# Eight conditioning blocks of a two-layer decoder trunk computed in the convolution parts of tiles 1 to 3 instead of the first feed-forward

**Trace summary.** How to read it: one execution, slowest core, us unless ns; L and a number is a source line. 1 busy time by engine, 2 the same in 40 slices (tenths; PEclk the granted TensorE clock), 3 DMA queues, 4 the chain that set the end, 5 groups by cost and what they waited for, 6 DMA issues and landing times.

```text
span 3649.0 us, 59770 instructions; the slowest of 8 cores (3626.0 to 3649.0 us)
## 1 busy us (share of the span) xinstructions
PE 3490.2 (96%) x22207; PEld 1760.2 (48%) x22207; DVE 1728.4 (47%) x3538; ACT 1492.6 (41%) x2634; POOL 808.2 (22%) x988
## 2 busy tenths in 40 slices
PE   5999999899999999999999999998999999999998
PEld 2545445544444455554445544455444444555443
DVE  3332226758586843323223222376677776432333
ACT  4221206656565653213213112266575756431222
POOL 1110110443434340101101101024252525200000
PEclk9999999999999999999999999999999999999999
DMA  8898995676666556868746667444858564554353
GB/s 157 151 138 151 145 153 148 175 227 216 209 215 190 169 129 128 137 104 136 130 83 126 125 125 143 89 144 126 258 183 245 183 197 141 131 100 87 57 123 86
DMA packets 139493, 543.83 MB, mean 149 GB/s; under 512 B 17712, under 2 KB 19408, under 8 KB 137168
## 3 DMA queue, kind: packets, MB, share of 16 engines
q0 software_dynamic: 54560, 230.81, 39.0%
q1 hardware_dynamic: 84656, 309.20, 26.0%
HBM read 717.43 MB, written 91.05 MB: 222 GB/s over the span
## 4 chain that ended last, share of the span: by engine, by line
PE 74%; DVE 9%; ACT 8%; DMA 5%; issue 4%; POOL 1%; DVEq 0%; SPq 0%; POOLq 0%; ACTq 0%
PE psum L515 74%; DMA ws<-ffn_w_gu 4%; ACT E L512 1%; ACT Rb L512 1%; DVE n_tmp L503 1%; ACT L512 1%; DVE E L503 1%; DVE MT L494 1%; ACT y_sq L512 1%; DVE sT L494 1%; DVE psum L494 1%; ACT psum L512 1%; ACT n_tmp L512 1%; DVE yg L503 1%; DVE yg L494 1%
## 5 line engine op out<-in xcount | busy, mean ns | idle before, releaser
L515 PE MATMUL psum<-P,ws 128*128 128x512 bf16 x5120 | 1152.8, 382 | 35.9 <-DMA ws<-ffn_w_gu 17.4
L515 PE MATMUL psum<-Q,ws 128*128 128x512 bf16 x5120 | 1144.3, 381 | 21.7 <-DMA ws<-ffn_w_gu 6.8
L515 PEld LDWEIGHTS psum<-P,ws 128*128 128x128 bf16 x5120 | 494.4, 98 | 614.3 <-issue 64.2
L515 PEld LDWEIGHTS psum<-Q,ws 128*128 128x128 bf16 x5120 | 493.5, 98 | 593.0 <-issue 35.6
L494 DVE TENSOR_TENSOR hid<-f_sg,psum 128x512 bf16<-128x512 f32 (+1 forms) x440 | 266.9, 607 | 907.8 <-PE psum L515 861.9
L515 PE MATMUL psum<-hid,wdq 128*128 128x512 bf16 (+1 forms) x3520 | 651.0, 347 | 0.0
L512 ACT ACTIVATE f_sg<-psum 128x512 f32<-128x512 f32 (+1 forms) x440 | 233.3, 531 | 818.3 <-PE psum L515 818.1
L515 PEld LDWEIGHTS psum<-hid,wdq 128*128 128x128 bf16 x3520 | 314.1, 98 | 330.0 <-issue 0.4
L503 DVE SCALAR_TENSOR_TENSOR x<-psum,modT,x 128x512 f32<-128x512 f32 x192 | 143.9, 750 | 464.5 <-PE psum L515 464.4
L494 POOL TENSOR_TENSOR E<-t_ac,Rb 128x512 f32<-128x512 f32 x136 | 140.6, 1058 | 360.5 <-DVE t_de L494 334.8
L512 ACT ACTIVATE n_tmp<-x 128x512 f32<-128x512 f32 x216 | 133.6, 624 | 210.0 <-DVE x L503 176.6
(11 more groups left out here) (212 smaller groups left out, 3544.5 us busy)
## 6 DMA issues: line engine op xcount, KB each, us to landing
ws<-wscr SPq DMA_DIRECT2D x336, 512.0 KB, 4.8
ws<-ffn_w_gu POOLq DMA_DIRECT2D x176, 512.0 KB, 9.8
wdq<-ffn_w_down POOLq DMA_DIRECT2D x64, 704.0 KB, 8.3
ws<-w_ada POOLq DMA_DIRECT2D x72, 512.0 KB, 7.2
Rb<-ascr SPq DMA_DIRECT2D x64, 512.0 KB, 5.3
wscr<-w_in POOLq DMA_DIRECT2D x50, 512.0 KB, 13.2
xscr<-x SPq DMA_DIRECT2D x32, 512.0 KB, 7.8
x<-xscr SPq DMA_DIRECT2D x32, 512.0 KB, 8.5
```

The source lines that it names most:

```text
L515: self.put(self.e.matmul(out, lhsT=lhsT, rhs=rhs, start=start, stop=stop), name, key)
```

**Timings so far.**

- median of 3 runs: 3652.38 us (3651.09 to 4073.54)
- profiled execution, its own time: 3650.56 us
- span of the profile, slowest core: 3649.0 us (cores 3626.0 to 3649.0)
- TensorE matmul, busy: 3490.2 us, 96%
- VectorE / ScalarE / GpSimd, busy: 47% / 41% / 22%
- granted TensorE clock, by core: 0.991 to 0.996
- loads of conditioning blocks: 72, 512 KB each as landed, 7.2 us to landing
- HBM: read 717.43 MB, written 91.05 MB

**Computes.**

```python
def trunk_layer(x, c, ...):                      # two layers, D = 1024, D_FF = 2816
    mod = jax.nn.silu(c) @ w_ada + b_ada         # conditioning, (B, 9D)
    sh1, sc1, g1, sh2, sc2, g2, sh3, sc3, g3 = jnp.split(mod, 9, axis=-1)
    h = modulate(rmsnorm(x, norm_ffn1), sh1, sc1)
    x = x + 0.5 * g1[:, None, :] * swiglu(h, ffn1_w_gu, ffn1_w_down)
    h = modulate(rmsnorm(x, norm_mix), sh2, sc2)
    proj = h @ w_in
    # z, xbc, dt, sc_b, sc_c, sc_h, gate_ssd, gate_sc
    # causal convolution of xbc, chunked SSD scan, short gated convolution,
    # gated merge of the two branches, output projection
    x = x + g2[:, None, :] * (merged @ w_o)
    h = modulate(rmsnorm(x, norm_ffn2), sh3, sc3)        # needs sh3 and sc3
    x = x + 0.5 * g3[:, None, :] * swiglu(h, ffn2_w_gu, ffn2_w_down)
    return x, ...
```

**Change tried.** The feed-forward call for tiles 0 and 1 of layer 0 is given `A(0, 5, 6)`, four blocks, where it had `A(0, 5, 8)`, twelve. The other eight blocks (24 to 31, the shift and scale of the second feed-forward) are put into the mixer: in tiles 1 and 2 after x/B/C blocks 3, 5 and 7, in tile 3 after blocks 3 and 5. Each takes its buffer from the ring behind the mixer blocks ahead of it. The order of casts stays as it is.

```diff
--- before.py
+++ after.py
@@ -255,6 +255,8 @@
                 for q in tl:
                     self.group("z", l, q, zi, zn, zi % 2, (5 if q == SMP else 4) if k == 0 else nb % 6)
                     nb += 1
+            if l == 0 and bi in {1: (3, 5, 7), 2: (3, 5, 7), 3: (3, 5)}.get(k, ()):
+                self.ada(len(self.S) - 1, 0, 24 + 3 * (k - 1) + (bi - 3) // 2, 7)
         u = len(tl)
         self.put(b0 + 3 * u, "da", l, k)
         self.put(b0 + 8 * u, "cum", l, k)
@@ -379,7 +381,7 @@
                 self.spread(self.norm(0, 0, SMP, 6), mid - 1, mid + 4)
                 self.put(mid, "set2")
             self.spread(self.norm(l, 0, 0, 6) + self.norm(l, 0, 1, 6), mid + (34 if l == 0 else 6), e - 4)
-            f, mid, d, e = self.ffn(l, 0, SB, 0, True, A(0, 5, 8) if l == 0 else A(1, 6, 8), C0[12:] if l == 0 else C1[34:44])
+            f, mid, d, e = self.ffn(l, 0, SB, 0, True, A(0, 5, 6) if l == 0 else A(1, 6, 8), C0[12:] if l == 0 else C1[34:44])
             self.spread(self.norm(l, 1, SMP, 6), f + 8, d - 2)
             for p in range(4):
                 self.put(f + 2 + 3 * p, "xst", l, 2, p)
```

**After the run.** Run time stayed within half a per cent, up by 0.49%.

| | before | after |
|---|---|---|
| median | 3652.58 us (5 runs) | 3671.43 us (5 runs) |
| ratio after to before | | 1.0049, 95% interval 1.0036 to 1.0062 |
| span, slowest core of the profile | 3649.0 us (core 1) | 3669.9 us (core 7) |
| TensorE matmul, busy | 3490.2 us | 3495.3 us |

A few executions of every kernel here, one of each of these two (4073.54 and 3881.73 us), lay far above the rest: the ratios leave them out, the medians count them. The change made the kernel 0.5% slower, some 18 us, and its time lies 11 us past the upper end of the forecast range.

A forecast was written before the change was run, and what follows sets the result against it. The prediction took the kernel as bound by TensorE, busy 96% of the span. Its terms, -3 us in the feed-forward and +1 us for VectorE, made -2 us on 3652.4 us: 3650 us, range 3638 to 3660 us.

The forecast's parts named there:

- 3 us gained in the feed-forward: First feed-forward of layer 0, last 231 us: eight loads fewer give back 3 us of TensorE's 4.6 us wait for weights.
- 1 us lost in the convolution parts: Convolution parts: VectorE gets about 0.5 us more per block; slack takes it except perhaps before the scan, 1 us in all.
- about four blocks of lead, some 14 us: Convolution parts: the ring of five weight buffers has this lead, at twelve blocks in 42 us.
- a mix block lands in 5.7 us: Convolution parts: landing time of a mix block, with DMA engines busy 77, 78 and 59%.
- 4.5 us of moved work: Computing eight blocks, 0.56 us of timeline each, taken off the feed-forward and added to the convolution parts.
- "at most" the 4.6 us of waits: First feed-forward of layer 0: eight loads fewer can give back at most TensorE's 4.6 us wait for weights.
- the one long wait might have another cause: First feed-forward of layer 0: a reason for taking 3 us of gain and not the whole 4.6 us.
- The moved work nets to zero: Feed-forward and convolution parts: 4.5 us off one and onto the other, net zero, because TensorE is full in both.
- TensorE bounds both places: Feed-forward: TensorE busy 223.3 of 231 us; convolution parts: 41.7 of 42, 42.0 of 42 and 41.0 of 41 us.
- strongest way to be slower: Convolution parts: late extra loads hold back mix blocks, eight stalls of some 3 us, 3675 us; slower by over 2%: 0.01.

**Why the prediction was wrong.**

The forecast was no change, 3650 us in 3638 to 3660: 3 us gained in the feed-forward, 1 us lost in the convolution parts. The kernel ended 0.5% slower, at 3671.43 us against 3652.58 us, 11 us past the range.

**The main cause.** Each conditioning block takes one of the five ring buffers that the mix blocks go through, so the mix blocks behind it are asked for later. The waits of TensorE for mix blocks in the mixer of layer 0 went from 0.1 to 17.7 us, on the mean of the eight cores, and that mixer grew by 27.7 us. With the same conditioning blocks computed at the same places, but read into buffers of their own, those waits were 0.8 us, the mixer grew by only 3.6 us, and the kernel ran at 0.9967 of the time before (interval 0.9939 to 0.9996), faster where the change was slower. The reads left earlier there than in the changed kernel, but one of them still stood beside the load of x/B/C block 7 in tiles 1 and 2 and slowed it as much (8.4 us to land on the median, 8.9 in the changed kernel, 6.3 before), and TensorE waited for that block once in 16 places, 0.3 us. So it is the lead, and not the slower landing alone, that makes the stalls.

**The step that failed: "about four blocks of lead, some 14 us".** From this it followed there that a block landing in 5.7 us is always in time. It took a mean for the whole ring, and took it as unchanged by an extra block. The lead is a property of each block. Buffers come free in the order in which blocks are done with, and a z block holds its buffer across an x/B/C block. Before, the blocks that were tightest had 10.4 to 12.1 us from the point at which their buffer came free to their first use (7 and 8 slots of 1.73 us, less the one in which the old block is still read). A conditioning block took one buffer of the ring, and each block behind it had to take the next, which came free later: x/B/C blocks 5 and 7 had 4 and 3 slots, and in the trace 5.5 and 3.8 us. Both stalls of tile 1 stand exactly ahead of those two blocks, 3.31 and 4.40 us long on the slowest core.

**The second half of that step: "a mix block lands in 5.7 us".** That is the median of the part. The load with the short lead is issued just ahead of a store of x and a load of the scan's rows, and took 8.2 us in the changed kernel (issued at 832.34, TensorE resumed at 840.52). With the conditioning loads cut to an eighth of their bytes it still took 7.9 us, on a core where whole loads made it 10.1. Before the change this block's load took 5.2 to 8.3 us to land, more than the median in most places, and its lead hid all of it. How much of the 8.2 us the two transfers behind it cost is not isolated. Landing times alone would not have done it: the longest in the changed kernel, 9.0 us for block 5 and, in 21 of 24 places, at most 10.5 us for block 7, fit in the 12.1 and 10.5 us that the old leads left.

**Which part is ring and which is traffic.** With the changed ring and an eighth of the conditioning bytes, the waits were 10.7 us and the mixer 16.6 us longer than before; the block with 4 slots of lead came in time in 16 of 24 places, and the one with 3 in none. Whole blocks bring 17.7 and 27.7 us. Whole blocks outside the ring bring 0.8 and 3.6 us. The short lead is needed for either stall; the traffic makes the nearly late block late (0.7 to 4.2 us a core) and the late one later (10.0 to 13.6 us). The Trainium skill, "DMA: Bandwidth & Descriptors", section "Queues, rings and completion order", says that each DMA engine takes packets in turn from the queues that have work for it. The trace agrees as far as it goes: on one core SyncE's load with 4 slots of lead took 8.6 us to land beside whole loads on GpSimd's queue, and on another 4.3 us beside the cut ones. No run here shows the turns themselves.

**The term left out: the clock.** The mixer grew by 27.7 us; the waits of TensorE of every kind grew by 16.6 us (39.5 to 56.1), and the moved work is 8 x 0.41 = 3.3 us. The 7.8 us left come with the stalls: behind the first stall of tile 1 the granted clock was 0.75 for 6.8 us, behind the second 0.50 for 4.5 us, and 24 matmuls took 7.03 us where 5.34 is usual. On 5.4 stalls a core that is 1.4 us for each. With the blocks in buffers of their own, and next to no stalls, TensorE's busy time in the mixer grew by the moved work alone (744.1 to 747.4 us), and in the changed kernel to 755.2 us, 7.7 us more. That all of it is clock is worked out, not isolated by a run.

**The gain in the feed-forward was larger than forecast.** The stage fell from 226.3 to 216.7 us, by 9.6, where 3 us of waits and 4.5 us of moved work made 7.5. The waits there were 4.6 us on the mean of the cores and all of them went, but for 0.2 us; the moved work is 3.3 us, since a conditioning block pushes what follows by 0.41 us and not by the 0.56 us that it stands in the timeline; the rest, 1.9 us, goes with a clock of 0.98 to 1.00 before and 1.00 on every core after. So "at most" the 4.6 us of waits was wrong, and so was the doubt that the one long wait might have another cause. With the eight blocks left out altogether the kernel ran at 0.9965 of the time before (interval 0.9949 to 0.9981), so this gain does reach the end.

**What held.** The moved work nets to zero: 3.3 us off one stage and on the other. TensorE bounds both places. VectorE took its two small operations a block with no loss that shows: with the blocks in buffers of their own, the mixer's waits of every kind rose by 0.3 us. The forecast's strongest way to be slower, an extra load in the ring of five that "lands late each time and holds back the mix blocks behind it", was right in its second half only. Mix blocks were held back, in 5.4 stalls a core of 3.3 us (17.7 us), where eight of 3 us were named. But no conditioning block came late: TensorE waited for none in the mixer, on any core. The 3675 us named for it came near the measured 3671 us in part by luck, with too many stalls and without the clock or the gain in the feed-forward. The range ended at 3660 us and left it out, because nothing in the argument had counted the lead block by block.

The sum, on the mean of the cores: -9.6 in the feed-forward, +27.7 in the mixer, -1.1 in the stretches around them, +17.0 us (3637.0 to 3654.0).

**What to carry to other kernels.**

When a load is put into a ring of buffers, list for each block the point at which its buffer comes free and the point at which it is first used, before and after; the mean depth says nothing, and one block's lead can halve. Compare the shortest lead with the slowest landing in that stretch, not with its median. Where a side load isn't part of the stream, a buffer that is idle for the moment keeps it out of the ring: here that turned a loss of 0.5% into a gain of 0.3%.

**What the runs showed of the hardware.**

A stall can cost TensorE more than its length. After 3.3 us without a matmul the granted clock was 0.75 on average over the next 6.8 us, and after 4.4 us without one it was 0.50 for 4.5 us, that is 1.2 GHz instead of 2.4. Behind a stall of 1.25 us, on another core, the same three groups of matmuls took the usual 5.34 us. The Trainium skill, "TensorE: Matmul & The Clock Gate", section "HAM oscillation — how this bites in real kernels", tells of the same in a kernel where each wait for a load is followed by matmuls at the lower clock; this trace agrees, with 7.03 us for 24 matmuls of 512 columns where 5.34 us is usual.

With its bytes cut from 512 to 64 KB as landed, a conditioning load still took 4.6 us to land (median of three in tile 1's part, one core), against 7.7 us for the whole one in that part of the changed kernel, on another core.

A read of 1 MB on GpSimd's queue slowed a load of 512 KB on SyncE's queue beside it from 6.3 to 8.4 us to landing, both medians of 16, and cost TensorE one wait of 0.3 us in these 16 places, where the load had 10.5 us of time.
